# Two-layer hybrid decoder with 32 experts: gate and up weights of an expert in one load

**Profile.** The page is one execution under the profiler, slowest core; times in us unless marked ns, Lnnn a source line. Parts: engine busy times, 40 slices in busy tenths (PEclk is TensorE's granted clock), DMA queues, the critical chain, the costliest instruction groups (busy, mean ns, idle before and its releaser), DMA issues.

```text
span 1255.1 us, 14676 instructions
## 1 busy us (share of the span) xinstructions
PE 1185.5 (94%) x5574; PEld 524.1 (42%) x5574; DVE 275.7 (22%) x814; ACT 206.3 (16%) x482; POOL 83.6 (7%) x125
## 2 busy tenths in 40 slices
PE   8999999999997999987999899989999997999985
PEld 7866533333332333333446656533333332333332
DVE  3425311111111111113133635211111110111113
ACT  1401111011010100111123642110110110101101
POOL 0000100000000000000100430100000000000000
PEclk9999999999998999999999899999999998999998
DMA  9974699999999999999983026699999999999993
GB/s 352 408 321 168 255 390 422 428 429 428 428 428 427 428 428 427 431 427 398 297 271 135 1 90 252 264 415 430 429 428 429 428 429 425 428 429 428 428 429 137
DMA packets 51373, 452.54 MB, mean 361 GB/s; under 512 B 4240, under 2 KB 8400, under 8 KB 26752
## 3 DMA queue, kind: packets, MB, share of 16 engines
q1 hardware_dynamic: 47904, 440.55, 85.5%
q0 software_dynamic: 2704, 9.23, 2.2%
q10 hardware_dynamic: 720, 2.12, 0.4%
HBM read 448.74 MB, written 3.15 MB: 360 GB/s over the span
## 4 chain that ended last, share of the span: by engine, by line
PE 77%; DMA 13%; ACT 4%; DVE 4%; issue 2%; POOL 0%; SPq 0%; DVEq 0%; POOLq 0%; ACTq 0%
PE bank L768 30%; PE bank L779 14%; DMA ring<-in_l_expert_w_up 11%; PE bank L788 8%; PE bank L529 6%; PE bank L474 4%; PE bank L501 4%; ACT work L1105 2%; PE bank L492 1%; PE bank L841 1%; PE bank L655 1%; DMA work<-x_rows,ints 1%; PE bank L627 1%; PE bank L769 1%; PE bank L743 1%
## 5 line engine op out<-in xcount | busy, mean ns | idle before, releaser
L768 PE MATMUL bank<-ring,work 128*64 128x512 f32 x1024 | 456.6, 599 | 24.9 <-issue 12.8
L769 PE MATMUL bank<-ring,work 128*64 128x512 f32 x1024 | 456.8, 600 | 0.0
L768 PEld LDWEIGHTS bank<-ring,work 128*64 128x64 f32 x1024 | 136.3, 138 | 330.1 <-issue 327.8
L779 PE MATMUL bank<-ring,work 128*64 128x512 f32 x512 | 232.2, 596 | 5.9 <-DVE work L1560 5.9
L780 PE MATMUL bank<-ring,work 128*64 128x512 f32 x512 | 232.2, 597 | 0.0
L1560 DVE TENSOR_TENSOR work<-work,bank 128x256 f32<-128x256 f32 x64 | 26.9, 421 | 626.3 <-ACT work L1097 626.3
L788 PE MATMUL bank<-work 64*128 64x512 f32 x512 | 127.2, 615 | 9.9 <-DVE work L1588 2.1
L769 PEld LDWEIGHTS bank<-ring,work 128*64 128x64 f32 x1024 | 136.5, 138 | 0.0
L1101 ACT ACTIVATE work<-bank 128x512 f32<-128x512 f32 x62 | 37.0, 597 | 591.4 <-PE bank L769 591.4
L779 PEld LDWEIGHTS bank<-ring,work 128*64 128x64 f32 x512 | 70.0, 138 | 150.3 <-issue 143.5
L423 POOL COPY work<-work 128x512 f32 x62 | 38.1, 615 | 803.8 <-PE bank L769 759.8
(11 more groups left out here) (239 smaller groups left out, 738.1 us busy)
## 6 DMA issues: line engine op xcount, KB each, us to landing
ring<-in_l_expert_w_gate SPq DMA_DIRECT2D x64, 2048.0 KB, 21.6
ring<-in_l_expert_w_up SPq DMA_DIRECT2D x64, 2048.0 KB, 25.8
ring<-in_l_expert_w_down SPq DMA_DIRECT2D x64, 2048.0 KB, 28.0
ring<-in_l_w_in SPq DMA_DIRECT2D x9, 2048.0 KB, 19.7
ring<-in_l_w_out SPq DMA_DIRECT2D x2, 2048.0 KB, 20.8
ring<-in_l_w_out SPq DMA_DIRECT2D x8, 512.0 KB, 16.6
ring<-in_l_w_in SPq DMA_DIRECT2D x4, 512.0 KB, 7.6
work<-in_l_ln_g POOLq DMA_DIRECT2D x4, 512.0 KB, 10.7
```

The lines of the kernel that those rows point to most:

```text
L768: mm(bank[4][0:64, :], window[:, k, :], wg[:, k, :], start=(k == 0), stop=(k == KT - 1))
L769: last = mm(bank[4][64:128, :], window[:, k, :], wu[:, k, :], start=(k == 0), stop=(k == KT - 1))
L779: mm(bank[6][0:64, :], hin[:, k, :], wd[:, k, 0:512], start=(k == 0), stop=(k == 3))
```

**Old kernel.**

- median of 3 runs: 1254.32 us (1253.79 to 1255.63)
- profiled execution: 1257.12 us, span 1255.1 us
- TensorE matmuls: 1185.5 us busy, 94% of the span
- transfers: 452.54 MB, 361 GB/s over the span
- SyncE's queue: 47904 packets, 440.55 MB
- packets under 8 KB / all: 26752 / 51373
- loads of the third expert's gate, up, down issued, layer 0: 81.77, 103.44, 111.19 us
- the same, layer 1: 748.04, 761.59, 769.34 us
- fourth expert's gate issued, layer 0 / layer 1: 140.09 / 798.23 us
- DMA share and GB/s from 200 to 300 us: 1.01, 428

**Computes.**

```python
def _hier_moe(x, w_rg, b_rg, w_re, b_re, w_gate, w_up, w_down):
    # top-1 group of 4, then the top-2 experts of the 8 in that group
    ...
    def expert_block(args):
        xb, eb = args
        h = jax.nn.silu(xb @ w_gate[eb]) * (xb @ w_up[eb])
        return h @ w_down[eb]
    ...

for layer in range(DEPTH):
    x = _layernorm(DN_ALPHA * x + mixers[layer](x), *norms1[layer])
    x = _layernorm(DN_ALPHA * x + _hier_moe(x, *moes[layer]), *norms2[layer])
```

**Modification.** Gate and up of one expert are laid out side by side in DRAM, as (32, 128, 2, 4096): for each partition 16 KB of gate, then 16 KB of up. The host does this before the launch. One load of 4.2 MB with 32 KB per partition fills the two neighbouring slots and counts on gate's semaphore alone; down stays a load of its own. The count of arrivals that is waited for is worked out anew. Each of the first three experts' combined loads waits for the later of its two slots.

```diff
 def arrived(n):
-    parts = n // RING + 1
-    for h in range(2):
-        m = MIX_BASE[1] + 7 + h
-        if n >= m and (n - m) % RING == 0:
-            parts += 3
+    parts = 0
+    for m in range(n % RING, n + 1, RING):
+        if m in (MIX_BASE[1] + 7, MIX_BASE[1] + 8):
+            parts += 4
+        elif any(EXP_BASE[L] <= m < EXP_BASE[L] + 3 * NE and (m - EXP_BASE[L]) % 3 == 1 for L in range(2)):
+            pass
+        else:
+            parts += 1
     return 16 * parts
...
+def load_in(n, src):
+    s = slot_of(n)
+    sp.dma_start(ring[:, s:s + 2, :], src).then_inc(full[s], 16)
...
 for e in range(3):
     for k, src in enumerate(expert_srcs(L, e)):
-        n = EXP_BASE[L] + 3 * e + k
+        n = EXP_BASE[L] + 3 * e + 2 * k
         m = n - RING - MIX_BASE[L]
-        if m >= 0:
+        if m >= 0 or (k == 0 and m == -1):
+            m += 1 - k
...
-        load(n, src)
+        (load, load_in)[k == 0](n, src)
...
-def expert_loads(e, r, parts=(0, 1, 2)):
+def expert_loads(e, r, parts=(0, 1)):
     for k, src in enumerate(expert_srcs(L, e)):
         if k not in parts:
             continue
-        used = ("gu_done", "gu_done", "down_done")[k]
+        used = ("gu_done", "down_done")[k]
         sp.wait_ge(S[used], NE * L + e - 2)
-        load(EXP_BASE[L] + 3 * r + k, src)
+        (load, load_in)[k == 0](EXP_BASE[L] + 3 * r + 2 * k, src)
...
+def arrive_in(n, i):
+    return arrive(EXP_BASE[L] + n, i, KT), ring[:, slot_of(EXP_BASE[L] + n + 1), :].rearrange("p (k c) -> p k c", k=KT)
 def expert_in(e, r, i):
     pe.wait_ge(S["xw_ready"], e + (NE - 1) * L)
-    wg, wu = [arrive(EXP_BASE[L] + 3 * r + k, i, KT) for k in range(2)]
-    gate_up(wg, wu, S["gu_done"])
+    gate_up(*arrive_in(3 * r, i), S["gu_done"])
...
-    for k in ("gate", "up", "down"):
-        arrays[f"l{L}_expert_w_{k}"] = x[f"l{L}_expert_w_{k}"]
+    arrays[f"l{L}_gate_up"] = np.stack([x[f"l{L}_expert_w_{k}"].reshape(NE, 128, 4096) for k in ("gate", "up")], axis=2)
+    arrays[f"l{L}_expert_w_down"] = x[f"l{L}_expert_w_down"]
```

More of the change, by code:

```diff
@@ L181, in program @@
         full = [sem(f"ring_full{i}") for i in range(RING)]
-        ovf = [{n: sem(f"ovf{L}_{n}") for n in "gate_in up_in down_in xw gu gu_evac turn silu h down y_evac sel eq out".split()} for L in range(2)]
+        ovf = [{n: sem(f"ovf{L}_{n}") for n in "gate_up_in down_in xw gu gu_evac turn silu h down y_evac sel eq out".split()} for L in range(2)]
         block = ctx.enter_context(nc.Block())
@@ L258, in expert_srcs @@
             def expert_srcs(L, e):
-                g, u, d = a[f"l{L}_expert_w_gate"], a[f"l{L}_expert_w_up"], a[f"l{L}_expert_w_down"]
+                d = a[f"l{L}_expert_w_down"]
+                gu = a[f"l{L}_gate_up"]
                 if type(e) is int:
-                    return [w[e].rearrange("(p k) c -> p k c", p=128) for w in (g, u, d)]
-                return [w[bass.ds(e, 1)].rearrange("o (p k) c -> p (o k) c", p=128) for w in (g, u, d)]
+                    return [gu[e], d[e].rearrange("(p k) c -> p k c", p=128)]
+                return [gu[bass.ds(e, 1)].rearrange("o p n c -> p (o n) c"), d[bass.ds(e, 1)].rearrange("o (p k) c -> p (o k) c", p=128)]
             for L in range(2):
@@ L325, in in_then_down @@
                         for r in range(3):
-                            expert_loads(sp.snap(i * 3 + r), r, (0, 1))
-                            expert_loads(sp.snap(i * 3 + (r - 1)), (r - 1) % 3, (2,))
+                            expert_loads(sp.snap(i * 3 + r), r, (0,))
+                            expert_loads(sp.snap(i * 3 + (r - 1)), (r - 1) % 3, (1,))
                 expert_loads(3, 0)
                 expert_loads(4, 1)
-                expert_loads(5, 2, (0, 1))
+                expert_loads(5, 2, (0,))
                 in_then_down(2, HALF // 3)
@@ L342, in again @@
                             sp.wait_ge(v["down"], e * (NWIN - 1))
-                        for k, src in enumerate(srcs):
-                            dst = ring[:, slot_of(EXP_BASE[L] + k), :].rearrange("p (k c) -> p k c", k=src.shape[1])
-                            sp.dma_start(dst, src).then_inc(v[("gate_in", "up_in", "down_in")[k]], 16)
+                        s = slot_of(EXP_BASE[L])
+                        sp.dma_start(ring[:, s:s + 2, :], srcs[0]).then_inc(v["gate_up_in"], 16)
+                        dst = ring[:, slot_of(EXP_BASE[L] + 2), :].rearrange("p (k c) -> p k c", k=4)
+                        sp.dma_start(dst, srcs[1]).then_inc(v["down_in"], 16)
                     again(0)
@@ L350, in _ @@
                 in_then_down(HALF // 3, 10)
[L351 to L355, removed]
+                expert_loads(30, 0, (0,))
+                expert_loads(29, 2, (1,))
+                expert_loads(31, 1, (0,))
+                expert_loads(30, 0, (1,))
+                expert_loads(31, 1, (1,))
             for t in range(NT):
@@ L820, in moe @@
                 pe.wait_ge(S["first_dve"], L + 1)
-                gate_up(arrive(EXP_BASE[L], 0, KT), arrive(EXP_BASE[L] + 1, 0, KT), S["gu_done"], xsT[:, :, 0:WIN])
+                gate_up(*arrive_in(0, 0), S["gu_done"], xsT[:, :, 0:WIN])
                 turn_rows(0)
@@ L867, in moe @@
                     with pe.Fori(0, NE) as e:
-                        for n in ("gate_in", "up_in", "down_in"):
+                        for n in ("gate_up_in", "down_in"):
                             pe.wait_ge(v[n], e * 16 + 16)
```

**Forecast.** The prediction took the weight transfers to bound both layers' ends; 0.3% off the transfer time, 0.003 x 805 = 2.4 us, nearly all on the path, went with a forecast of 1251.9 us, between 1247.5 and 1257.0 us.

**Outcome.** The edit hardly moved the run time (-0.39%).

The changed kernel took 1251.1 us (median of 8 runs, 1248.86 to 1252.65), the kernel before 1255.18 us in the same comparison (8 runs, 1253.79 to 1257.76). The ratio is 0.9961, 95% interval 0.995 to 0.9972: 0.28 to 0.50% faster, 3.5 to 6.3 us. The two medians differ by 4.1 us (quotient 0.9967, inside the interval of the ratio).

The account below looks back on a forecast made before the run.

Parts of the forecast that it names:

- the bound: Transfers set the end of both layers; TensorE's nine waits for an up matrix, 12.1 us, are the most faster ones give.
- the end of a load: One load completion fewer per expert; with the packets, estimated at 0.3% off the transfer time, 2.4 us.
- 380 and 425 us: The time, in the first and second layer, for which the transfers were said to set the layer's end.
- the price of a packet: About 2 ns per packet beside 612 ns for 16 KB, from 418 GB/s at 2 KB rows and 428 at 16 KB.
- What was said to cost nothing: Third expert's gate load waits for its neighbour's slot, 81.77 to 103.44 us in layer 0; queues then idle anyway.
- The way to slower: 32 KB packets delay the token gather and transfers lose 0.4% of rate: +3 us, 1257.5 us; chance of slower 0.20.

**Why the prediction was right, and which of its terms were off.**

**The direction, the time and the bound were right.** The forecast was 1251.9 us, the measured median 1251.1. It rested on the transfers setting the end of both layers. They did: TensorE waited 12.1 us in all for the up matrices near the ends of the layers before, 8.3 us for the joint gate and up after, and in both kernels the chain of waits runs through a transfer to the last expert of each layer. The last experts of layers 0 and 1 started 4.24 and 5.57 us earlier. Only part of that is faster transfers: in a kernel with the new layout and waits but two 16 KB-packet loads, no faster than before in its median, they started 3.40 and 2.23 us earlier too. Against that kernel the changed one gains 0.84 and 3.34 us.

**The size was too small.** The forecast was a gain of 2.4 us; by the ratio of 0.9961 it was 4.9 us (3.5 to 6.3), by the medians 4.1. That the forecast time fits so well is in part luck. The median of before was 1254.32 us in its first three runs and 1255.18 in the comparison, and two wrong terms partly made up for each other: the packets were put too cheap and the end of a load too dear.

**The main cause is the packets of 32 KB, at a fixed price of about 9.5 ns for each packet on its DMA engine.** Gate and up bring 128 packets instead of 256, 8 fewer on each of the 16 engines, which takes 0.075 us off the 14.692 us of an expert's loads. In the trace before, the DMA engines last run short of loads at about 187 us in layer 0 and at about 843 us in layer 1 (busy us of each engine, granted clock, DMA share, GB/s):

```profile
185.00:190.00 5.00, 5.00 (x26) 1.71 (x22) 0.00 (x0) 0.96 (x2) 0.62 (x1) 1.00 0.65 203
840.00:845.00 5.00, 5.00 (x26) 1.58 (x22) 0.00 (x0) 0.60 (x1) 0.61 (x1) 1.00 0.94 351
```

From there to the last expert of each layer, 187 to 565 us and 845 to 1219 us, about 52 experts are loaded at 14.6 us each, so the estimate is 52 x 0.075 = 3.9 us. The forecast had counted 380 and 425 us; the second is some 50 us too long. One load with 16 KB packets gave no gain at all (ratio 1.0001). Packets of 8 KB, 24 more per engine and expert, lost 12 us (ratio 1.0097), with 0.232 us more per expert, which is again 9.7 ns per packet.

**The term that was too small: the price of a packet, put at 2 ns.** The stretch from 40 to 80 us of the trace before was taken for one of 2 KB rows, at 418 GB/s. It was a mixed one. Its packet counts say so:

```profile
DMA packets 2951, 16.72 MB, mean 418 GB/s; under 512 B 174, under 2 KB 190, under 8 KB 2222
```

Only 2032 packets lie between 2 and 8 KB; at 2 KB each they are a quarter of the 16.72 MB, and nearly all the rest came in packets of 16 KB, the first experts' weights. The stretch that is free of those is 20 to 38 us:

```profile
DMA packets 3058, 7.06 MB, mean 392 GB/s; under 512 B 69, under 2 KB 69, under 8 KB 3057
```

There 2989 data packets, of 2362 B in the mean, took 16 x 18 us, or 96.4 ns each; from 200 to 550 us 9149 packets of 16384 B took 612 ns each. The line through the two has 9.5 ns at zero bytes and 0.0368 ns per byte. The price that the kernels with 32 KB and 8 KB packets then showed (9.4 and 9.7 ns) stood in the trace of before. From it the gain would have been worked out as 52 x 8 x 9.5 ns = 4.0 us.

**A term that was too large: the end of a load.** The forecast took 0.3% off the transfer time for the packets and one completion less per expert. Eight packets less at its own 2 ns are 0.016 us of 14.7, or 0.1%; the other 0.2% was left for the completion, and no row gave it. It is worth nothing that shows: leaving out 16 small packets per expert left the rate at 428 GB/s, and adding 48 in the kernel with 8 KB packets left it at 421 to 422. The Trainium skill (DMA: Bandwidth & Descriptors, "Anatomy of one DMA — SWDGE (gpsimd) path") calls the semaphore write on trn2 "essentially free". These loads come from SyncE's queue instead, and the two runs agree with it.

**What was said to cost nothing cost nothing.** The third expert's gate load does start later (with its up load, at 101.71 us instead of 81.77), and a kernel with these later waits, the new layout and two loads took the time of before (1.0001).

**The way to slower did not come about.** Packets of 32 KB were to hold up the gather of tokens and lower the rate. The rate rose to 430 GB/s, and the gather took 5.3 us from issue to landing (median of 8) where it took 5.4 before. The 1.3 us for which TensorE waited for the gather before are not in the list of waits after, but that goes with the clock and not with the packets. Of the six traces, the three whose clock is lowered between 130 and 136 us (mean 0.72 to 0.77) have no such wait, among them one with 16 KB and one with 8 KB packets; the three with full clock there have waits of 0.5 to 2.0 us.

**What to carry to other kernels.**

Where the transfers limit and the engines are always busy, count packets, not loads: in this kernel merging two loads helped only when the contiguous run of each partition in DRAM got longer. The saving is the packets taken from one engine times the fixed price, and that price is read from two stretches of the kernel's own trace with different packet lengths, after looking at the packet counts of each to see that it is pure. By the chain of waits here, a gain of this kind reaches the end only for as many loads as lie between the point where the queue last ran short and the last load waited for. That it ends when the compute engine no longer waits is reasoning; no run here went that far.

**What the runs showed of the hardware.**

- A packet on the SyncE queue's DMA engines cost about 9.5 ns beside its bytes: the line through 2.4 and 16 KB has 9.5, the step from 16 to 8 KB gave 9.7 and that from 16 to 32 KB 9.4. 428 GB/s at 16 KB was therefore not the ceiling. With no price per packet the same line gives 16 / 0.0368 = 435 GB/s as an estimate. The Trainium skill (DMA: Bandwidth & Descriptors, "Where 436 GB/s comes from") puts the fabric's limit on trn2 at 435.2 GB/s; no run here reached it over a whole steady stretch, where the highest was 430.
- The end of a load (16 small packets) took no transfer time that could be measured when a queue always had more behind it: 755, 1143 and, at 8 KB, 1125 and 2250 of them in 350 us changed the bytes moved by less than 0.03% in each pair.
- A row pitch of 32 KB in DRAM, with 16 KB read at a time, moved the same 149.81 MB in 350 us as two blocks apart.
- Slow spells of TensorE's clock fell at different places in kernels that differ only in their loads: at 8 and 160 us in one (granted clock 0.52 and 0.67), at 130 us in another (0.72 of 6 us, 1.7 us lost). Two single traces can't be compared to a microsecond without looking at them: two kernels with 16 KB packets and medians within 0.5 us (ratio 1.0001) differed by 3.40 us at the end of layer 0.
